# Levels 4 and 5 of a blocked triangular inverse: packed 64x64 diagonal blocks in two corners of the array in place of whole 128x128 maps

### What does this kernel compute?

```python
kb = k * beta[..., None]
lmat = jnp.where(strict, jnp.einsum('nbhid,nbhjd->nbhij', kb, k) * decay, 0.0)
amat = lmat + jnp.eye(CHUNK)
rhs = jnp.concatenate([v * beta[..., None], kb * jnp.exp(gcum)[..., None]], axis=-1)
sol = lax.linalg.triangular_solve(amat, rhs, left_side=True, lower=True, unit_diagonal=True)
u, w = sol[..., :dv], sol[..., dv:]
def step(s, xs):
    v_new = u_i - w_i @ s
    o = qg_i @ s + attn_i @ v_new
    s = s * gl_i + kd_i.T @ v_new
```

### What does the change do?

The inverse of a map up to level 5 is block diagonal, with two blocks of 64x64. The two blocks are now stored side by side: rows 0 to 63 of a packed tile hold the first, rows 64 to 127 the second, so a group's four heads take 256 columns rather than 512. Each product of levels 4 and 5, and each turn, is made as two products of 64x64, one in the corner of the first 64 rows and columns of the array and one in the other corner, for each of four heads. A turn, before a transpose, is a product with the identity. VectorE, ScalarE and GpSimd handle the packed tiles, of half the width. Level 5 writes the blocks that level 6 needs into separate whole tiles (W_S), whose remaining corner GpSimd sets to zero once a layer. At level 6 z is written negated rather than subtracted. GpSimd spreads the next wave's blocks after the last z of a wave, where one of its two halves had started after the last y.

```diff
@@ -287,7 +288,12 @@
     amap = place("amap", [P, MAPS, P], at=region_raw)
     wk_at = [region_w + (32 + 2 * i) * KB for i in range(8)] + [region_r + (48 + 2 * i) * KB for i in range(3)] + [region_m + 13 * KB]
     wk = [place(f"wk{i}", [P, GROUP, P], at=at) for i, at in enumerate(wk_at)]
+    W_S = wk[0:4]
+    packed = lambda slots: [wk[s][:].rearrange("p (u h) c -> p u (h c)", u=2)[:, u].rearrange("p (h c) -> p h c", h=GROUP)
+                            for s in slots for u in range(2)]
+    P_C, P_B = packed((4, 5)), packed((6, 7))
     W_Y = wk[8:12]
+    P_Y = packed((8, 9, 10, 11))[::2]
     decay_ring = wk[8:11]
     lb = place("lb", [P, 4, 33 * BLK], at=region_w + 32 * KB)
...
@@ -715,7 +715,11 @@
 
             pool.wait_ge(cc_ready, a + 1)
             for j in range(4):
-                expanded(pool, W_B[0][j], bc, j, 0, block_mask).then_inc(w_pool[j], 1)
+                expanded(pool, P_B[j], bc, j, 0, block_mask).then_inc(w_pool[j], 1)
+            pool.wait_ge(w_pool[3], event("pool", 3, a, 0, "be"))
+            for j in range(4):
+                rows_of, cols_of = (SECOND, FIRST) if j < 2 else (FIRST, SECOND)
+                steps.settle(pool.memset(W_S[j][rows_of, :, cols_of], 0.0))
 
             for e, (c, quad) in enumerate(MAP_ORDER):
                 pool.wait_ge(kq_copied, N_MAP * a + e + 1)
@@ -730,12 +734,10 @@
                 pool.tensor_tensor(dst, dn_v[:, c, heads_of(quad)], small(SM_BETA, c, d, quad), ALU.mult).then_inc(w_pool[j], 1)
 
             def spread_next(w):
-                for j in range(4):
-                    mm(j, w, "y6")
-                    expanded(pool, W_C[w + 1][j], cc, j, w + 1, block_mask).then_inc(w_pool[j], 1)
-                for j in range(4):
-                    mm(j, w, "z6")
-                    expanded(pool, W_B[w + 1][j], bc, j, w + 1, block_mask).then_inc(w_pool[j], 1)
+                for compact, tiles in ((cc, P_C), (bc, P_B)):
+                    for j in range(4):
+                        mm(j, w, "z6")
+                        expanded(pool, tiles[j], compact, j, w + 1, block_mask).then_inc(w_pool[j], 1)
 
             for j in range(4):
                 mm(j, 0, "z6")
...
@@ -1037,10 +1039,19 @@
                 def mm(j, name):
                     act.wait_ge(w_mm[j], event("mm", j, a, w, name))
 
-                for lev in LEVELS[:-1]:
-                    for j in range(4):
-                        mm(j, f"t{lev}")
-                        act.activation(W_B[w][j].rearrange("p h c -> p (h c)"), ps[4 + j][:], ACT.Copy).then_inc(w_act[j], 1)
+                def turned_half(j, rows_of):
+                    return ps[4 + j][rows_of, 0:GROUP * HALF].rearrange("p (h c) -> p h c", h=GROUP)
+
+                for j in range(4):
+                    mm(j, "t4")
+                    act.activation(P_B[j], turned_half(j, slice(0, P)), ACT.Copy).then_inc(w_act[j], 1)
+                for j in range(4):
+                    mm(j, "t5")
+                    if j < 2:
+                        act.activation(P_B[j][FIRST], turned_half(j, FIRST), ACT.Copy).then_inc(w_act[j], 1)
+                    else:
+                        act.activation(W_S[j][FIRST, :, FIRST], turned_half(j, FIRST), ACT.Copy)
+                        act.activation(W_S[j][SECOND, :, SECOND], turned_half(j, SECOND), ACT.Copy).then_inc(w_act[j], 1)
                 for j in range(4 if w else 0):
                     d, quad = divmod(j, 2)
                     mm(j, "qs")
...
@@ -1505,20 +1516,28 @@
                 def mm(j, name):
                     dve.wait_ge(w_mm[j], event("mm", j, a, w, name))
 
+                def half_bank(i, rows_of=slice(0, P)):
+                    return ps[i][rows_of, 0:GROUP * HALF].rearrange("p (h c) -> p h c", h=GROUP)
+
                 for lev in LEVELS:
                     for j in range(4):
                         mm(j, f"y{lev}")
                         if lev == LEVELS[-1]:
-                            ins = dve.tensor_copy(W_Y[j][FIRST, :, SECOND], bank(j)[FIRST, :, SECOND])
+                            ins = dve.tensor_copy(P_Y[j][FIRST], half_bank(j, FIRST))
                         else:
-                            ins = dve.tensor_tensor(W_Y[j][:], bank(j), per_head(level_mask[lev - LEVELS[0]]), ALU.mult)
+                            ins = dve.tensor_tensor(P_Y[j], half_bank(j), per_head(level_mask[lev - LEVELS[0]]), ALU.mult)
                         ins.then_inc(w_dve[j], 1)
                     for j in range(4):
                         mm(j, f"z{lev}")
-                        keep, of = W_C[w][j], bank(4 + j)
                         if lev == LEVELS[-1]:
-                            keep, of = (W_B[w][j][SECOND, :, FIRST], of[SECOND, :, FIRST]) if j >= 2 else (keep[FIRST, :, SECOND], of[FIRST, :, SECOND])
-                        dve.tensor_tensor(keep, keep, of, ALU.subtract).then_inc(w_dve[j], 1)
+                            rows_of, cols_of = (FIRST, SECOND) if j < 2 else (SECOND, FIRST)
+                            ins = dve.tensor_scalar(W_S[j][rows_of, :, cols_of], half_bank(4 + j, rows_of), -1.0, None, ALU.mult)
+                        elif lev == LEVELS[1] and j < 2:
+                            dve.tensor_tensor(W_S[j][SECOND, :, SECOND], P_C[j][SECOND], half_bank(4 + j, SECOND), ALU.subtract)
+                            ins = dve.tensor_tensor(W_S[j][FIRST, :, FIRST], P_C[j][FIRST], half_bank(4 + j, FIRST), ALU.subtract)
+                        else:
+                            ins = dve.tensor_tensor(P_C[j], P_C[j], half_bank(4 + j), ALU.subtract)
+                        ins.then_inc(w_dve[j], 1)
                     if w == 2 and lev == LEVELS[1]:
                         dve.wait_ge(c0_sq, a + 1)
                         dve.tensor_reduce(sumsq[:, 0:HEADS], first_sq, AX.X, ALU.add).then_inc(o_sum, 1)
...
@@ -1949,10 +1968,16 @@
                     ins = pe.matmul(ps[bank][:, h * P:(h + 1) * P], lhsT(h), rhs(h), start=True, stop=True)
                 return ins
 
-            def quarter(bank, rows_of, cols_of, lhsT, rhs):
+            def quarter(bank, rows_of, lhsT, rhs):
                 for h in range(GROUP):
-                    out_of = ps[bank][rows_of, h * P + cols_of.start:h * P + cols_of.stop]
+                    out_of = ps[bank][rows_of, h * HALF:(h + 1) * HALF]
                     ins = pe.matmul(out_of, lhsT(h), rhs(h), start=True, stop=True)
+                return ins
+
+            def diagonal(bank, lhsT, rhs, halves_of=(FIRST, SECOND)):
+                for h in range(GROUP):
+                    for half in halves_of:
+                        ins = pe.matmul(ps[bank][half, h * HALF:(h + 1) * HALF], lhsT(half, h), rhs(half, h), start=True, stop=True)
                 return ins
 
             def key_map(e):
...
@@ -2027,9 +2052,10 @@
                         if w == 2 or d == 0:
                             dv(j, "o", w - 1)
                     if lev == LEVELS[-1]:
-                        quarter(j, FIRST, SECOND, lambda h: amap[SECOND, i + h, FIRST], lambda h: W_C[w][j][SECOND, h, SECOND]).then_inc(w_mm[j], 1)
+                        of = (lambda h: W_S[j][SECOND, h, SECOND]) if j < 2 else (lambda h: P_C[j][SECOND, h])
+                        quarter(j, FIRST, lambda h: amap[SECOND, i + h, FIRST], of).then_inc(w_mm[j], 1)
                     else:
-                        four(j, lambda h: amap[:, i + h], lambda h: W_C[w][j][:, h]).then_inc(w_mm[j], 1)
+                        diagonal(j, lambda half, h: amap[half, i + h, half], lambda half, h: P_C[j][half, h]).then_inc(w_mm[j], 1)
 
                 def z_product(j, lev):
                     dv(j, f"y{lev}")
@@ -2044,24 +2070,27 @@
                         else:
                             dv(j, "st", 1)
                     if lev < LEVELS[-1]:
-                        ins = four(4 + j, lambda h: W_B[w][j][:, h], lambda h: W_Y[j][:, h])
+                        ins = diagonal(4 + j, lambda half, h: P_B[j][half, h], lambda half, h: P_Y[j][half, h])
                     elif j < 2:
-                        ins = quarter(4 + j, FIRST, SECOND, lambda h: W_B[w][j][FIRST, h, FIRST], lambda h: W_Y[j][FIRST, h, SECOND])
+                        ins = quarter(4 + j, FIRST, lambda h: P_B[j][FIRST, h], lambda h: P_Y[j][FIRST, h])
                     else:
-                        ins = quarter(4 + j, SECOND, FIRST, lambda h: W_Y[j][FIRST, h, SECOND], lambda h: W_B[w][j][FIRST, h, FIRST])
+                        ins = quarter(4 + j, SECOND, lambda h: P_Y[j][FIRST, h], lambda h: W_S[j][FIRST, h, FIRST])
                     ins.then_inc(w_mm[j], 1)
 
-                def turn(j):
-
-                    for h in range(GROUP):
-                        ins = pe.transpose(ps[4 + j][:, h * P:(h + 1) * P], W_C[w][j][:, h], ident[:])
+                def turn(j, lev):
+
+                    eye = lambda half, h: ident[half, half]
+                    if lev == LEVELS[-1] and j < 2:
```

(41 more changed lines are left out.)

### What did one profiled run look like?

How to read it: one execution, slowest core, us unless ns; L and a number is a source line. 1 busy time by engine, 2 the same in 40 slices (tenths; PEclk the granted TensorE clock), 3 DMA queues, 4 the chain that set the end, 5 groups by cost and what they waited for, 6 DMA issues and landing times.

```text
span 3414.9 us, 50246 instructions
## 1 busy us (share of the span) xinstructions
PE 3268.5 (96%) x18052; PEld 3026.2 (89%) x18052; DVE 2511.8 (74%) x4181; ACT 1369.7 (40%) x2446; POOL 307.8 (9%) x360
## 2 busy tenths in 40 slices
PE   7999998989999999899999999999999999899998
PEld 7899897979999998868998998899899998888997
DVE  7888976667887885567887887788778886666444
ACT  2333566243334334354334333433433365534332
POOL 0000104510000001000001001000100010641001
PEclk9999999999999999999999999999999999999999
DMA  6555320034544553213553544255445431013331
GB/s 262 217 201 214 117 81 1 26 148 182 205 178 173 210 207 120 103 39 153 202 223 128 213 198 164 111 215 201 158 178 214 178 116 51 22 42 116 124 129 74
DMA packets 62770, 503.33 MB, mean 147 GB/s; under 512 B 6416, under 2 KB 14608, under 8 KB 16320
## 3 DMA queue, kind: packets, MB, share of 16 engines
q1 hardware_dynamic: 60512, 493.12, 37.4%
q0 software_dynamic: 2144, 8.68, 0.7%
HBM read 497.06 MB, written 4.72 MB: 147 GB/s over the span
## 4 chain that ended last, share of the span: by engine, by line
PE 87%; DVE 7%; POOL 2%; ACT 1%; issue 1%; DMA 1%; SPq 0%; DVEq 0%; POOLq 0%; ACTq 0%
PE bank L1759 77%; PE bank L1949 5%; DMA mod_raw<-mod_w 1%; POOL x L662 1%; PE bank L1955 1%; PE bank L2057 1%; PE bank L1900 1%; DVE mod_junk L431 1%; DVE xS_lo L1269 1%; POOL rstd L650 1%; DVE split_lo L1199 0%; DVE x L1348 0%; PE bank L1769 0%; DVE xhat L1344 0%; DVE xS_lo L1290 0%
## 5 line engine op out<-in xcount | busy, mean ns | idle before, releaser
L1759 PE MATMUL bank<-xS_hi,split_hi 128*128 128x386 f32 (+2 forms) x3344 | 1146.6, 343 | 22.0 <-DVE xS_lo L1269 13.0
L1759 PE MATMUL bank<-xS_lo,split_hi 128*128 128x386 f32 (+2 forms) x3344 | 1136.0, 340 | 0.0
L1759 PE MATMUL bank<-xS_hi,split_lo 128*128 128x386 f32 (+2 forms) x3344 | 1134.5, 339 | 0.0
L1199 DVE TENSOR_TENSOR split_lo<-raw,split_hi 128x1024 fp32r<-128x1024 f32 x644 | 779.5, 1218 | 285.8 <-ACT split_hi L814 285.7
L814 ACT ACTIVATE split_hi<-raw 128x1024 fp32r<-128x1024 f32 x644 | 653.2, 1053 | 479.4 <-DMA raw<-ffn_w 342.6
L431 DVE SCALAR_TENSOR_TENSOR mod_junk<-mod_raw,cond 128x1024 f32<-128x1024 f32 x536 | 655.8, 1224 | 61.6 <-DVE mod_junk L431 34.3
L1759 PEld LDWEIGHTS bank<-xS_hi,split_hi 128*128 128x128 f32 (+1 forms) x3344 | 629.3, 188 | 37.8 <-issue 14.9
L1759 PEld LDWEIGHTS bank<-xS_lo,split_hi 128*128 128x128 f32 (+1 forms) x3344 | 633.0, 189 | 10.2 <-issue 2.0
L1759 PEld LDWEIGHTS bank<-xS_hi,split_lo 128*128 128x128 f32 (+1 forms) x3344 | 630.9, 189 | 1.1
L1759 PE MATMUL bank<-split_hi,hid_hi 128*128 128x512 f32 x1056 | 416.5, 394 | 2.3 <-DVE hid_lo L1324 2.3
L1759 PE MATMUL bank<-split_hi,hid_lo 128*128 128x512 f32 x1056 | 414.3, 392 | 0.0
(11 more groups left out here) (272 smaller groups left out, 3206.1 us busy)
## 6 DMA issues: line engine op xcount, KB each, us to landing
raw<-ffn_w SPq DMA_DIRECT2D x176, 1536.0 KB, 7.6
mod_raw<-mod_w SPq DMA_DIRECT2D x134, 1024.0 KB, 4.8
raw<-a_in_w SPq DMA_DIRECT2D x20, 1536.0 KB, 6.5
raw<-b_in_w SPq DMA_DIRECT2D x8, 1536.0 KB, 6.3
raw<-a_out_w SPq DMA_DIRECT2D x4, 1536.0 KB, 7.6
mod_first<-mod_w SPq DMA_DIRECT2D x5, 1024.0 KB, 21.7
mod_first<-mod_rows SPq DMA_DIRECT2D x5, 1024.0 KB, 23.7
raw<-b_out_w SPq DMA_DIRECT2D x2, 1536.0 KB, 6.6
```

Of the source, the lines that this page charges most:

```text
L1199: dve.tensor_tensor(split_lo[:, unit.slot, q, 0:w], raw[:, unit.slot, q, 0:w], f32(split_hi[:, unit.slot, q, 0:w]), ALU.subtract).then_inc ...
L1759: ins = pe.matmul(out, lhsT, rhs, start=start and i == 0, stop=stop and i == 2)
```

### How long did it take before?

| what | value |
|---|---|
| median of three runs | 3415.22 us (3412.93 to 3415.93) |
| span of the profiled execution | 3414.9 us |
| TensorE (PE) busy | 3268.5 us (96%) |
| VectorE (DVE) busy | 2511.8 us (74%) |
| ScalarE (ACT) busy | 1369.7 us (40%) |
| GpSimd (POOL) busy | 307.8 us (9%) |
| PE's share of the chain that ended last | 87% |
| mean granted TensorE clock | 0.982 |

### Did it help?

New time over old: 0.9893, so faster.

| kernel | median, us | lowest to highest | ratio to before, 95% interval |
|---|---|---|---|
| before | 3415.35 | 3412.93 to 3415.93 | |
| after | 3378.89 | 3375.58 to 3382.85 | 0.9893 [0.9881, 0.9905] |

The kernel became 36.5 us (1.1%) faster. The profiled execution after the change has a span of 3381.0 us. First the head of its page: span, busy time of each engine, and the chain's shares.

A forecast was written before the change was run, and what follows sets the result against it. TensorE was taken to bound the kernel in the inverse's stretch. Waves 1 and 2 of both layers were to save 4 x 5.8 = 23 us and wave 0 2 x 5.5 = 11, together 34, giving 3381 us (range 3364 to 3412).

The forecast's parts named there:

- The direction: Whole kernel: faster by over 0.2% at a chance of 0.79, within 0.2% at 0.07, slower at 0.14.
- the main term: Inverse, TensorE: the two corners run together, so a set takes 0.50 us instead of 0.89, sixteen sets a wave.
- the sum: Both layers' inverses: 23 us from waves 1 and 2 plus 11 from wave 0, 34 us less in all.
- The overlap read from attention: Attention's two matmuls on different row halves took 0.92 us, not 1.33; without drain perhaps 0.55 of the time in sequence.
- The rival, that the shared bank forces the corners apart: Inverse: corners writing one bank run one after the other, 3.1 us a wave lost, 3434 us; chance of slower 0.14.
- A wave's gain: Each wave of the inverse: 6.2 us from sixteen sets, less six dearer turn sets, leaves 5.8 us.
- GpSimd as the next limit in wave 0: Wave 0: GpSimd idles 4.96 us before the scaled values, plus about one freed; gain at most 6, counted 5.5 an inverse.
- just fit: Wave 0: TensorE's own gain of 5.8 us stays just under GpSimd's cap of 6 us.
- VectorE keeps up: Inverse: VectorE's halved operations, 0.42 us at 256 columns a row against 0.69 at 512, keep pace with TensorE.

### Why was the prediction right, and where its sum was off?

The prediction was 3381 us, and 3378.89 were measured. The direction and the main term held; two terms of the sum were off and nearly cancelled. Waves 1 and 2 gave 30.5 us where 23 were forecast, and wave 0, with what it lost again behind a new wait, gave 6.2 where 11 were forecast. That the total came this close is luck.

**The main cause.** The products of levels 4 and 5 and of the turns now lie in two corners of the array that share neither rows nor columns, and the corners run at the same time. A set for four heads takes 0.466 us where the whole-map set took 0.89. With as many products of the same size, the same tiles and evictions, but every product in the first corner (the second block's are left out, and the first block's made twice), the kernel took 3449.8 us, 71 more than the changed kernel and 34 more than the one before. About 37 us of the 71 arise in waves 1 and 2 at the full clock (9.3 or 9.4 us a wave against undisturbed waves of the changed kernel, four waves); most of the rest is wave 0 at half the clock. So the smaller products and the halved tiles are worth nothing by themselves (a wave with one corner took 41.8 us, the old one 40.9, the changed one 32.5). What counts is that neighbours in the queue use disjoint parts of the array.

**The overlap read from attention.** The prediction took the overlap from another place of the same trace, two score products on different row halves in 0.92 us where 1.33 would be needed in sequence, and guessed 0.55 of the time in sequence. Those two products shared the array's columns and wrote to two banks, so that it would carry over to two corners and one bank was a guess. It was 0.51 (0.466 of 0.91). This step held. The Trainium skill says in "TensorEngine Tiling (Array Packing)", section "Key Properties", that different tiles can load weights and multiply in parallel; the trace agrees, with 0.466 against 0.91 us.

**The rival, that the shared bank forces the corners apart.** It did not happen: both corners write into one PSUM bank, each to its own 64 partitions, and still eight products take the time of four. The Trainium skill says in the same page, section "Gotcha 1: PSUM Pressure", that different row tiles cannot access the same PSUM bank simultaneously; for two corners on disjoint partitions this case measured the contrary, with the same 0.466 us.

**A wave's gain was mis-sized: 5.8 us forecast, 8.45 measured.** Up to the first product of level 6 a wave lost 6.5 us (forecast 6.0). The rest, 2.0 us, is a term that the sum did not have: y of level 6 and the turns of level 5 stand next to each other in the queue. Before, a product of 64x64 stood between transposes of 128x128, and both were dearer at each change (a y set 0.60 us where four corner products in a row take 0.46, four transposes 0.59 instead of 0.44). Now both are products of 64x64, in part on different row halves, and the stretch takes 2.72 us instead of 4.76. One after the other its products would take about 3.7 us (an estimate: six sets at 0.46 and two at 0.466), so some 1.0 us of the 2.0 is overlap and 1.1 the changes that are gone. With every product in the first corner, where y of level 6 and the turns differ by their row half alone, the stretch took 3.40 us for 40 products that need 4.6 in sequence (an estimate from the 0.114 us of one), so row halves do overlap here. The Trainium skill says in the same page, section "Key Properties", that a change of tiling mode drains TensorE, which fits the 0.29 us that a pair of changes cost before; no run here separates that drain from the overlap.

**GpSimd as the next limit in wave 0.** The prediction capped wave 0's gain at 6 us, by the time that GpSimd had to spare, and counted 5.5 us an inverse. Up to the first use of wave 0's solution 6.2 and 4.9 were measured, because TensorE now waits 3.7 and 6.1 us for the scaled values, for which GpSimd had no time until its twelve masks were done. As a cap the step held within 0.2 us; that TensorE's own gain would "just fit" under it did not, as these waits show.

**What the sum left out: a lower clock behind the wait.** Behind the two waits the granted clock was 0.54 and 0.57 for 6.4 us, and the rest of wave 0 took 13.8 and 13.6 us instead of 11.3. That is 4.8 us given back which the prediction had not seen. With eight of the twelve masks moved behind the spreading of wave 1's blocks, wait and low clock both vanished, the rest of wave 0 took 11.2 us, and the kernel took 3364.8 us, 14.1 less.

**VectorE keeps up.** It does, with more room than thought: with the mask of y at its old width, 0.69 us instead of 0.42, the kernel took 3377.0 us, no difference that the runs resolve, and wave 2 took the same 32.46 us. One small wait is new: at the start of waves 1 and 2 TensorE waits 0.2 to 0.3 us for VectorE's copy of the outputs, which the kernel before did not have.

**The sum.** Forecast 34 us: 23 from waves 1 and 2, 11 from wave 0. Measured by the chains 36.7: wave 0 up to its solution 11.1, the rest of wave 0 -4.8, wave 1 13.6, wave 2 16.9. One piece stays open: in the profiled execution the second inverse's wave 1 saved 5.1 us where the first saved 8.5. A gap of 1.9 us, with a lower clock behind it, stands in that place. Two such gaps each, of 0.2 to 1.5 us, appear in the executions with moved masks and with the wide mask. All five end 1.3 to 1.5 us after a transfer of 16 KB in an instruction queue has ended (here the gap at 2970.81 us, the transfer at 2969.35), so TensorE probably waited for its instructions; this was not tried.

### What carries over to other kernels?

Block-diagonal products gained here from small tiles of the array only because neighbours in the queue used disjoint parts of it. Order them so that the corners alternate (four and then four cost 6 us more in this kernel), and price two corners by half of their time in sequence. Disjoint rows alone already gave some overlap, in the attention and in the y of level 6 beside the turns. Look in the same trace for a place that already overlaps row halves, and ask which neighbours of the changed products will overlap as well. When the bounding engine gets faster, look for the engine that hands it the next operand: here GpSimd's work for later waves stood ahead of what was needed first, and reordering it was worth another 14 us.

### What did the runs show of the hardware that was not expected?

- With all products in one corner, TensorE's granted clock stayed at 0.52 and 0.50 over 27 us of the first inverse (573 to 600), and at 0.50 over 30 us of the second (2970 to 3000), though the engine was busy throughout; in waves 1 and 2 of the same execution, where 128x128 products had run just before, the same kind of products ran at 1.00. With whole maps the clock in this place was 0.54 until 579.5 us and 1.00 from there, and with two corners 0.50 until 577 and 0.91 on average over the next 13 us.
- Corners need not alternate product by product: with four products in one corner and then four in the other, sixteen records still took the time of ten (0.57 us).
- A wait of 3.7 us of the bounding engine cost another 2.5 us, through the lower clock behind it. A wait does not always do this: with the corners one after the other TensorE waited 2.5 us in both inverses, and the granted clock behind it was 0.71 over 5.9 us in the first and 1.00 over 11.2 us in the second.
